# Inverse standard deviation of the gated branch's LayerNorm, by GpSimd pow in place of ScalarE Sqrt and VectorE reciprocal

## The chip, the cores and the metric

The kernel runs on the 8 cores of one Trainium2 chip. Each core runs the same program on its own share of the batch: 2048 prompt tokens and 128 decoder tokens, 2176 in all, as 17 tiles of 128 tokens. The time of a run is that of the slowest core, in microseconds (us). Five engines work side by side on a core, each on its own in-order queue: TensorE (PE; its weight loads are PEld), VectorE (DVE), ScalarE (ACT), GpSimd (POOL) and SyncE (SP), which here only starts transfers. They meet through semaphores that the program waits on by hand.

## The reference, cut to what matters

One decoder layer: a modulated RMSNorm and an input projection whose columns go to a state-space branch and to a gated branch, then a merge of both, an output projection and a convolutional feed-forward. The change lies in the gated branch:

```
def layer_norm(x, g, b):
    xc = xf - jnp.mean(xf, axis=-1, keepdims=True)
    y = xc * lax.rsqrt(jnp.mean(xc * xc, axis=-1, keepdims=True) + EPS)
    return (y * g + b).astype(x.dtype)

def gmlp_gate(u, v, ln_g, ln_b, w_sp, b_sp):        # u, v = gelu of 512 columns each
    v = layer_norm(v, ln_g, ln_b)
    ...
    s = einsum('hts,ncshd->ncthd', w, vc) + b_sp    # causal 128 x 128 mixing, 8 heads
    return u * s, v
```

## The kernel before, in words

The program is a chain of stages (front, state-space, gated branch, merge, output, feed-forward). Each stage is a block of its own in which every engine has its list of instructions, written out by hand in order; the next stage starts when all engines have left the block. The change touches only `stage_gm`, the gated branch.

In it a token tile t (0 to 16) goes through this chain. `s_...` are the semaphores.

- PE multiplies 8 pairs of 128x512 for v(t), L1055, into bank 2 or 4 of PSUM by turns; ACT applies gelu into `vg`, L1093.
- DVE takes the statistics (`bn_stats` L1127, `bn_aggr` L1132) and adds EPS to the variance, L1135. ACT takes the square root, L1097. DVE takes the reciprocal, L1140, and normalises `vg` in place, L1143.
- POOL multiplies by the gain, L1009, and adds the bias, L1011, into `vl`.
- ACT casts to bf16 into `vb`, L1103. PE mixes, L1067. DVE adds the mixing bias (L1153, in `stmp`) and multiplies with gelu(u) into `ygT`, L1160.

Gelu(u) is made for four tiles at a time: at every fourth tile PE first computes four groups q = 0 to 3 of u, L1049, into two banks by turns, so that group 2 waits for the gelu of group 0 (L1088). The last block has one tile, and its u groups have 128 columns.

The queues are skewed: at step s, PE does (u of the block, v(s), mix(s-3)), ACT does (gelu of u, gelu of v(s), root(s-1), cast(s-2)), DVE does (statistics(s), normalise(s-1), output(s-3)), and POOL goes tile by tile. `s_var` tells that variance + EPS is there, `s_sd` that the root is, `s_nrm` that the tile is normalised, `s_lb` that the bias is added.

ScalarE has its functions in tables; a switch of tables shows in the trace as ACT_TABLE_LOAD under the line of the instruction that needs it.

Of the kernel before, what the change touches and what calls it, by code (L numbers as in the profile page):

```python
# [10 lines left out]
AF = mybir.ActivationFunctionType  # L11
ALU = mybir.AluOpType
# [4 lines left out]
NT = 17  # L17
# [7 lines left out]
def cw(wdr):  # L25
    return wdr.rearrange("(k p) n -> p k n", p=128)
# [934 lines left out]
def stage_gm(nc, K):  # L961
    pb, ident, hT, ygT = K.pb, K.ident, K.hT, K.ygT
    with contextlib.ExitStack() as ph:
        def mk(name, shape, dt=F32):
            return ph.enter_context(nc.sbuf_tensor(name, list(shape), dt))
# [9 lines left out]
        vg = [mk("vg%d" % i, [128, 512]) for i in range(4)]  # L975
        vl = [mk("vl%d" % i, [128, 512]) for i in range(2)]
        vb = [mk("vb%d" % i, [128, 512], BF16) for i in range(2)]
        st6 = [mk("st6_%d" % i, [128, 6]) for i in range(3)]
        mv = [mk("mv%d" % i, [128, 2]) for i in range(3)]
        stmp = [mk("stmp%d" % i, [128, 4, 128]) for i in range(2)]  # L980
        s_w = K.sem("g_w_in")
        s_c = K.sem("g_const_in")
# [1 line left out]
        s_io = K.sem("g_iota"); s_b = K.sem("g_mask_step"); s_sps = K.sem("g_WS_psum"); s_WS = K.sem("g_WS")  # L984
        s_ups = K.sem("g_u_psum"); s_u = K.sem("g_u")
        s_vps = K.sem("g_v_psum"); s_vg = K.sem("g_v")
        s_ln = K.sem("g_ln_step"); s_var = K.sem("g_var"); s_sd = K.sem("g_sd"); s_nrm = K.sem("g_normed")
        s_lg = K.sem("g_ln_gain"); s_lb = K.sem("g_ln_rows"); s_vb = K.sem("g_vb"); s_sv = K.sem("g_sv_out")
        s_mps = K.sem("g_mix_psum"); s_mix = K.sem("g_mix"); s_yg = K.sem("g_yg")

        with nc.Block() as block:  # L991
            @block.gpsimd
            def _(e):
                e.dma_start(out=wGM[:, :, 0:512], in_=cw(K.win[:, 512:1024])).then_inc(s_w, 16)
                e.dma_start(out=wGM[:, :, 512:1024], in_=cw(K.win[:, 1024:1536])).then_inc(s_w, 16)
                K.load_mw(e, 0)
                K.load_mw(e, 1)
                e.iota(ti1[:], [[1, 16], [0, 8]], base=0, channel_multiplier=0).then_inc(s_io, 1)
                e.iota(ti2[:], [[0, 128]], base=0, channel_multiplier=1).then_inc(s_io, 1)
                e.iota(ti3[:], [[0, 16], [1, 8]], base=0, channel_multiplier=-1).then_inc(s_io, 1)  # L1000
                e.wait_ge(s_w32, 2)
                e.affine_select(WmT32[:], WmT32[:], [[0, 8], [1, 128]], ALU.is_ge, 0.0, base=0, channel_multiplier=-1).then_inc(s_msk, 1)
                e.wait_ge(s_c, 176)
                for t in range(NT):
                    l = vl[t % 2]
                    e.wait_ge(s_nrm, t + 1)
                    if t >= 2:
                        e.wait_ge(s_vb, t - 1)
                    e.tensor_tensor(l[:], vg[t % 4][:], lng_bc[:], ALU.mult).then_inc(s_lg, 1)  # L1009
                    e.wait_ge(s_lg, t + 1)  # L1010
                    e.tensor_tensor(l[:], l[:], lnb_bc[:], ALU.add).then_inc(s_lb, 1)  # L1011
# [59 lines left out]
            @block.scalar  # L1071
            def _(e):
                for bank in range(2):
                    e.wait_ge(s_wps, bank + 1)
                    e.copy(WmT32[:, bank * 4:(bank + 1) * 4, :], pb[bank][:].rearrange("p (h t) -> p h t", t=128)).then_inc(s_w32, 1)
                e.wait_ge(s_msk, 1)
                e.copy(WmT[:], WmT32[:]).then_inc(s_W, 1)
                for step in range(NT + 2):
                    t = step
                    if t < NT:  # L1080
                        bi = t // 4
                        tn = TBS[bi][1]
                        if t % 4 == 0:
                            if bi >= 2:
                                e.wait_ge(s_yg, 4 * (bi - 1))
                            for q in range(4):
                                e.wait_ge(s_ups, 4 * bi + q + 1)
                                e.activation(gu[bi % 2][:, q, 0:tn], pb[q % 2][:, 0:tn], AF.Gelu_apprx_tanh).then_inc(s_u, 1)  # L1088
                        vbank = 2 if t % 2 == 0 else 4
                        e.wait_ge(s_vps, t + 1)  # L1090
                        if t >= 4:
                            e.wait_ge(s_lg, t - 3)
                        e.activation(vg[t % 4][:], pb[vbank][:], AF.Gelu_apprx_tanh).then_inc(s_vg, 1)  # L1093
                    t = step - 1
                    if 0 <= t < NT:
                        e.wait_ge(s_var, t + 1)
                        e.activation(mv[t % 3][:, 1:2], mv[t % 3][:, 1:2], AF.Sqrt).then_inc(s_sd, 1)  # L1097
                    t = step - 2
                    if t >= 0:
                        e.wait_ge(s_lb, t + 1)  # L1100
                        if t >= 2:
                            e.wait_ge(s_mps, t - 1)
                        e.copy(vb[t % 2][:], vl[t % 2][:]).then_inc(s_vb, 1)  # L1103

            @block.vector
            def _(e):
                e.wait_ge(s_io, 3)
                e.tensor_single_scalar(ti2[:], ti2[:], 3, ALU.arith_shift_right).then_inc(s_b, 1)
                e.wait_ge(s_b, 1)
                e.tensor_tensor(bm8[:], ti1[:], ti2[:], ALU.is_equal).then_inc(s_b, 1)  # L1110
                e.tensor_single_scalar(E8[:], ti3[:], 0, ALU.is_equal).then_inc(s_b, 1)
                e.wait_ge(s_msk, 1)
                for h in range(8):
                    e.tensor_copy(A1[:, h, :].rearrange("p (n j) -> p n j", j=8),
                                  WmT32[0:8, h, 0:8].unsqueeze(1).to_broadcast([8, 16, 8])).then_inc(s_b, 1)
                e.wait_ge(s_b, 11)
                for h in range(8):
                    e.wait_ge(s_sps, h // 4 + 1)
                    e.tensor_tensor(WmS[:, h, :], pb[h // 4][:, (h % 4) * 128:(h % 4 + 1) * 128], bm8[:], ALU.mult).then_inc(s_WS, 1)
                e.wait_ge(s_c, 176)  # L1120
                ln = 0
                for step in range(NT + 3):
                    t = step
                    if t < NT:
                        s6, m = st6[t % 3], mv[t % 3]
                        e.wait_ge(s_vg, t + 1)
                        e.bn_stats(s6[:], vg[t % 4][:]).then_inc(s_ln, 1)  # L1127
                        ln += 1
                        e.wait_ge(s_ln, ln)
                        if t >= 3:  # L1130
                            e.wait_ge(s_nrm, t - 2)
                        e.bn_aggr(m[:], s6[:]).then_inc(s_ln, 1)  # L1132
                        ln += 1
                        e.wait_ge(s_ln, ln)
                        e.tensor_scalar(m[:, 1:2], m[:, 1:2], EPS, None, ALU.add).then_inc(s_var, 1)  # L1135
                    t = step - 1
                    if 0 <= t < NT:
                        m = mv[t % 3]
                        e.wait_ge(s_sd, t + 1)
                        e.reciprocal(m[:, 1:2], m[:, 1:2]).then_inc(s_ln, 1)  # L1140
                        ln += 1
                        e.wait_ge(s_ln, ln)
                        e.tensor_scalar(vg[t % 4][:], vg[t % 4][:], m[:, 0:1], m[:, 1:2], ALU.subtract, ALU.mult).then_inc(s_nrm, 1)  # L1143
                    t = step - 3
                    if t >= 0:
                        bi, tt = t // 4, t % 4
                        sbank = 3 if t % 2 == 0 else 5
                        stm = stmp[t % 2]
                        e.wait_ge(s_mps, t + 1)
                        if t >= 2:  # L1150
                            e.wait_ge(s_yg, t - 1)
                        if t < 16:
                            e.tensor_tensor(stm[:], pb[sbank][:].rearrange("p (a t) -> p a t", t=128), bsp[:], ALU.add).then_inc(s_mix, 1)  # L1153
                        else:
                            e.tensor_tensor(stm[:].rearrange("p a (n j) -> p a n j", j=8),
                                            pb[sbank][:].rearrange("p (a n j) -> p a n j", n=16, j=8),
                                            bsp[:, :, 0:8].unsqueeze(2).to_broadcast([128, 4, 16, 8]), ALU.add).then_inc(s_mix, 1)
                        e.wait_ge(s_mix, t + 1)
                        e.wait_ge(s_u, 4 * bi + 4)
                        e.tensor_tensor(ygT[:, :, t * 128:(t + 1) * 128], stm[:], gu[bi % 2][:, :, tt * 128:(tt + 1) * 128], ALU.mult).then_inc(s_yg, 1)  # L1160
# [790 lines left out]
```

## Time and profile before

| | us |
|---|---|
| median of 3 runs | 1395.97 |
| the runs | 1391.18, 1395.97, 1447.34 |
| span of the profiled execution (slowest core) | 1386.4 |
| PE busy in it | 1096.4 |
| DVE, ACT, POOL busy | 786.5, 550.2, 380.2 |
| gated branch, first u matmul to last `ygT` (446.9 to 559.8) | 113.0 |
| granted clock, die 0 and die 1 | 0.885, 0.882 |

Of the profiled execution the page gives the span, first to last instruction of its slowest core, and no separate run time. The span lies 4.8 us under the fastest of the three runs and 9.6 us under their median; that remainder is what lies around the span and the scatter of runs. A busy share over the whole span is a mean over stages with different limits, so the gated branch is read by itself below. PEclk and granted clock are shares of 2.4 GHz.

### The profile page before, as it was taken

What the parts mean: (1) busy time and instruction counts of PE and PEld (TensorE: products, weight loads), DVE (VectorE), ACT (ScalarE), POOL (GpSimd) and SP (SyncE); (2) the same over time, 40 slices, a digit from 0 to 9 for tenths busy, and PEclk for the clock granted to TensorE, in tenths of its full rate; (3) what the DMA queues carried; (4) which work ended last, traced back from release to release, by engine and by line L of the source; (5) the groups of instructions that cost most, each with busy time, mean ns of one, the idle gap of its engine ahead of it and who ended that gap; (6) DMA issues with size and microseconds to landing.
All of it is one profiled execution on the core that took longest, in us unless ns stands there. A gap on an engine that the chain in (4) does not pass through costs nothing. (4 is left out here: it accounts for less than half of the span.)

```text
span 1386.4 us, 18582 instructions; the slowest of 8 cores (1371.4 to 1386.4 us)
## 1 busy us (share of the span) xinstructions
PE 1096.4 (79%) x6174; PEld 566.8 (41%) x6174; DVE 786.5 (57%) x1352; ACT 550.2 (40%) x809; POOL 380.2 (27%) x331
## 2 busy tenths in 40 slices
PE   2677663674522875899999877998999999998997
PEld 2565441332211332444544333443444455554443
DVE  5663655455601365445545568576772289999322
ACT  3434432344320686333333345444441155555111
POOL 2000001202103354021110200675552255663122
PEclk9898865666565887899999999999999999999999
DMA  9641166315069100363360895899962277761132
GB/s 192 91 117 56 46 145 114 59 38 101 18 8 139 13 1 1 84 69 43 57 69 1 181 279 178 135 138 140 101 65 88 107 110 69 69 64 14 54 121 91
DMA packets 185778, 120.19 MB, mean 87 GB/s; under 512 B 130800, under 2 KB 171500, under 8 KB 185524
## 3 DMA queue, kind: packets, MB, share of 16 engines
q0 software_dynamic: 148336, 52.47, 35.1%
q1 hardware_dynamic: 37348, 66.53, 16.9%
q8 instruction: 51, 0.84, 0.2%
q14 instruction: 43, 0.35, 0.1%
HBM read 147.28 MB, written 23.61 MB: 123 GB/s over the span
## 5 line engine op out<-in xcount | busy, mean ns | idle before, releaser
L1610 PE MATMUL pp<-hT,gy_region 128*128 128x512 bf16 (+1 forms) x1408 | 311.8, 382 | 5.7 <-DMA gy_region<-w_up 4.1
L1610 PEld LDWEIGHTS pp<-hT,gy_region 128*128 128x128 bf16 x1408 | 136.7, 98 | 171.7 <-issue 12.2
L1622 PE MATMUL pp<-wdn,aT 128*128 128x512 bf16 x748 | 163.5, 382 | 2.3 <-DVEq L1796 2.3
L1514 POOL TENSOR_TENSOR aT<-Cg,Cv 128x1024 bf16<-128x1024 f32 (+1 forms) x44 | 103.4, 2349 | 72.3 <-DVE Cv L1726 40.2
L1622 PEld LDWEIGHTS pp<-wdn,aT 128*128 128x128 bf16 x748 | 73.5, 98 | 91.6 <-issue 4.9
L832 PE MATMUL pp<-uT,KC 128*128 128x272 bf16 x144 | 29.0, 341 | 72.1 <-ACT fin_p L881 67.9
L1526 POOL TENSOR_TENSOR x1t<-x1t,yt 128x512 f32<-128x512 f32 x34 | 43.0, 1265 | 133.2 <-DVE yt L1763 133.1
L1674 ACT ACTIVATE junk<-x1t 128x1024 bf16<-128x1024 f32 x17 | 18.0, 1056 | 148.3 <-POOL x1t L1526 148.3
L1647 ACT ACTIVATE Cv<-pp,bcv,wc 128x1024 f32<-128x1024 f32 (+1 forms) x44 | 52.8, 1199 | 52.5 <-PE pp L1610 52.3
L1188 POOL DMA_DIRECT2D gy_region<-w_up x44 | 41.2, 937 | 108.5 <-POOLq L1214 49.0
L1647 ACT ACTIVATE Cg<-pp,bcv,wc 128x1024 f32<-128x1024 f32 (+1 forms) x44 | 52.9, 1202 | 43.3 <-PE pp L1610 43.1
L1240 PE MATMUL pp<-hT,wga 128*128 128x512 bf16 (+1 forms) x320 | 67.0, 353 | 2.2 <-PEq L991 2.2
L1255 PE MATMUL pp<-hT,wgb 128*128 128x512 bf16 (+1 forms) x320 | 65.4, 347 | 0.0
L1367 PE MATMUL pp<-wo_gated,mergedT 128*128 128x512 bf16 x256 | 60.6, 393 | 1.7 <-PEq L1214 1.7
L1285 DVE SCALAR_TENSOR_TENSOR tB<-pp,bgl,tB 128x512 f32<-128x512 f32 (+1 forms) x40 | 26.8, 670 | 60.7 <-PE pp L1250 54.0
L273 PE MATMUL pp<-dg,xt 128*128 128x128 f32 x256 | 38.8, 323 | 22.9 <-ACT hT L368 16.1
L1763 DVE TENSOR_TENSOR yt<-pp,gf_bc 128x512 f32<-128x512 f32 x34 | 23.4, 688 | 56.7 <-PE pp L1622 54.3
L1663 ACT ACTIVATE Cg<-Cg 128x1024 f32<-128x1024 f32 (+1 forms) x44 | 46.1, 1049 | 21.3 <-DVE Cg L1726 20.3
L832 PEld LDWEIGHTS pp<-uT,KC 128*128 128x128 bf16 x144 | 13.6, 109 | 86.9 <-issue 83.8
L908 DVE TENSOR_TENSOR m<-Sr,Ec 128x256 f32<-128x256 f32 x16 | 6.9, 431 | 72.9 <-ACT Si L865 46.8
L273 PEld LDWEIGHTS pp<-dg,xt 128*128 128x128 f32 x256 | 38.0, 237 | 23.9 <-issue 23.6
L884 ACT ACTIVATE gy_region<-pp 128x272 bf16<-128x272 f32 x32 | 43.1, 1393 | 11.4 <-PE pp L836 11.2
(316 smaller groups left out, 2063.8 us busy)
## 6 DMA issues: line engine op xcount, KB each, us to landing
gy_region<-w_up POOLq DMA_DIRECT2D x88, 256.0 KB, 6.1
xt<-x SPq DMA_DIRECT2D x17, 512.0 KB, 7.7
xtB<-x SPq DMA_DIRECT2D x17, 512.0 KB, 5.7
x_scratch<-xtB SPq DMA_DIRECT2D x17, 512.0 KB, 5.7
x1t<-x_scratch SPq DMA_DIRECT2D x17, 512.0 KB, 3.3
y<-x1t SPq DMA_DIRECT2D x17, 512.0 KB, 2.6
wadB<-w_ada POOLq DMA_DIRECT2D x8, 1024.0 KB
wdn<-w_down POOLq DMA_DIRECT2D x8, 704.0 KB, 20.0
```

What stands on the lines that cost most here:

```text
L273: ins = e.matmul(pb[g % 3][:, tt * 128:(tt + 1) * 128], xt[t % NX][:, k * 128:(k + 1) * 128], dg[t % NX][:], start=True, stop=True)
L832: e.matmul(pb[bank][:, 0:NCH], KC[:, q, tau, :], uT[:, q, j - tau, :], start=(tau == 0), stop=False)
L884: e.activation(gy5T[:, q, :, j], pb[2 + j % 2][:, 0:NCH], AF.Gelu_apprx_tanh).then_inc(s_y, 1)
L1240: ins = e.matmul(pb[0][:, 0:tn], wga[r][:, k, :], hT[:, k, t0:t0 + tn], start=(k == 0), stop=(k == 7))
L1255: ins = e.matmul(pb[1][:, 0:tn], wgb[r][:, k, :], hT[:, k, t0:t0 + tn], start=(k == 0), stop=(k == 7))
L1367: ins = e.matmul(pb[2 * (t % 2) + h], mergedT[:, k, t * 128:(t + 1) * 128], w[:, k, h * 512:(h + 1) * 512], start=(k == 0), stop=(k == 7))
L1514: e.tensor_tensor(aT[:, i, 0:m], Cg[n % 2][:, 0:m], Cv[n % 2][:, 0:m], ALU.mult).then_inc(s_at, 1)
L1526: e.tensor_tensor(x1t[m % 2][:, sl], x1t[m % 2][:, sl], yt[:, sl], ALU.add).then_inc(s_yr, 1)
L1610: ins = e.matmul(ps[:, c0:c0 + n_], W[:, k, half, :], h2T[:, k, t0 + c0:t0 + c0 + n_], start=(k == 0), stop=(k == 7))
L1622: ins = e.matmul(ps[:, h * 512:(h + 1) * 512], aT[:, kc, loc:loc + 128], wdn[:, kc, h * 512:(h + 1) * 512], start=(kc == 0), stop=(kc == 21))
L1647: e.activation(C[:, 0:m], pp[at[un] % 4][:, halo:halo + m], AF.Identity, bias=bcv[:, c:c + 1], scale=wc[:, c, 2:3]).then_inc(s_tap, 1)
L1663: e.activation(Cg[n % 2][:, 0:m], Cg[n % 2][:, 0:m], AF.Gelu_apprx_tanh).then_inc(s_ge, 1)
```

## The change

POOL gets a tile `minus_half` of 128x1, filled once with -0.5, and a helper `root(t)` that computes rstd = (variance + EPS) ** -0.5 with one `tensor_tensor` of 128x1 into a tile of its own (three buffers). `root(0)` stands ahead of POOL's loop, and `root(t + 1)` ahead of the gain of tile t. ACT loses its Sqrt, DVE its reciprocal and the semaphore step behind it; the normalising instruction reads `rstd` in place of the second column of `mv`.

```
+        rstd = [mk("rstd%d" % i, [128, 1]) for i in range(3)]
+        nh = mk("minus_half", [128, 1])
...
+                e.memset(nh[:], -0.5).then_inc(s_nh, 1)
...
+                e.wait_ge(s_nh, 1)
+
+                def root(t):
+                    e.wait_ge(s_var, t + 1)
+                    if t >= 3:
+                        e.wait_ge(s_nrm, t - 2)
+                    e.tensor_tensor(rstd[t % 3][:], mv[t % 3][:, 1:2], nh[:], ALU.pow).then_inc(s_sd, 1)
+
+                root(0)
                 for t in range(NT):
+                    if t + 1 < NT:
+                        root(t + 1)
                     l = vl[t % 2]
                     e.wait_ge(s_nrm, t + 1)
...
-                    t = step - 1
-                    if 0 <= t < NT:
-                        e.wait_ge(s_var, t + 1)
-                        e.activation(mv[t % 3][:, 1:2], mv[t % 3][:, 1:2], AF.Sqrt).then_inc(s_sd, 1)
                     t = step - 2
...
                         e.wait_ge(s_sd, t + 1)
-                        e.reciprocal(m[:, 1:2], m[:, 1:2]).then_inc(s_ln, 1)
-                        ln += 1
-                        e.wait_ge(s_ln, ln)
-                        e.tensor_scalar(vg[t % 4][:], vg[t % 4][:], m[:, 0:1], m[:, 1:2], ALU.subtract, ALU.mult).then_inc(s_nrm, 1)
+                        e.tensor_scalar(vg[t % 4][:], vg[t % 4][:], m[:, 0:1], rstd[t % 3][:], ALU.subtract, ALU.mult).then_inc(s_nrm, 1)
```

On POOL, at the start of the loop of the gated branch, the rows before are these (`vl` is the tile with gain and bias, `vg` the normalised gelu):

```order
L1009 TENSOR_TENSOR vl0<-vg0,lng_bc 128x512
L1011 TENSOR_TENSOR vl0<-vl0,lnb_bc 128x512
L1009 TENSOR_TENSOR vl1<-vg1,lng_bc 128x512
L1011 TENSOR_TENSOR vl1<-vl1,lnb_bc 128x512
L1009 TENSOR_TENSOR vl0<-vg2,lng_bc 128x512
```

And of the changed kernel, at the same place on POOL:

```order
L1013 TENSOR_TENSOR rstd0<-mv0,minus_half 128x1
L1013 TENSOR_TENSOR rstd1<-mv1,minus_half 128x1
L1023 TENSOR_TENSOR vl0<-vg0,lng_bc 128x512
L1025 TENSOR_TENSOR vl0<-vl0,lnb_bc 128x512
L1013 TENSOR_TENSOR rstd2<-mv2,minus_half 128x1
L1023 TENSOR_TENSOR vl1<-vg1,lng_bc 128x512
```

The gain of tile t now stands behind the pow of tile t + 1, and so behind the variance of tile t + 1.

On DVE, one step in the middle of the stage, before:

```order
L1127 BN_STATS st6_1<-vg0 128x6
L1132 BN_AGGR mv1<-st6_1 128x2
L1135 TENSOR_SCALAR mv1<-mv1 128x1
L1140 RECIPROCAL mv0<-mv0 128x1
L1143 TENSOR_SCALAR vg3<-vg3,mv0 128x512
```

And the same step of the changed kernel:

```order
L1137 BN_STATS st6_1<-vg0 128x6
L1142 BN_AGGR mv1<-st6_1 128x2
L1145 TENSOR_SCALAR mv1<-mv1 128x1
L1150 TENSOR_SCALAR vg3<-vg3,mv0,rstd0 128x512
L1160 TENSOR_TENSOR stmp1<-pp2,bsp 128x512
L1167 TENSOR_TENSOR ygT<-stmp1,gu_blk0 128x4x128
```

The normalising instruction follows the variance directly; it was already one step behind the statistics of its own tile.

## Rows read from the trace of the kernel before

**Rows 1.** The page: the span, and the shares of the chain that ended last.

```profile
span 1386.4 us, 18582 instructions; the slowest of 8 cores (1371.4 to 1386.4 us)
PE 22%; DVE 8%; issue 4%; DMA 2%; ACT 0%; POOL 0%; DVEq 0%; POOLq 0%; SPq 0%; ACTq 0%
```

**Rows 2.** Windows of the gated branch, cut where DVE starts statistics 0, 4, 8, 12, 16.

```profile
core 7: us, PE busy (x) PEld busy (x) DVE busy (x) ACT busy (x) POOL busy (x), PEclk, DMA share, GB/s
458.80:479.27 20.47, 17.02 (x80) 7.19 (x78) 8.09 (x20) 14.29 (x20) 7.85 (x6) 0.83 0.00 0
479.27:502.01 22.74, 17.61 (x98) 7.44 (x96) 14.06 (x28) 18.02 (x25) 11.18 (x8) 0.92 0.00 1
502.01:525.14 23.13, 18.62 (x98) 7.66 (x96) 14.03 (x28) 18.06 (x25) 11.18 (x8) 0.85 0.00 1
525.14:547.57 22.43, 13.31 (x95) 6.83 (x92) 14.29 (x28) 16.79 (x25) 11.18 (x8) 0.77 0.00 1
547.57:560.00 12.43, 1.69 (x24) 1.13 (x24) 9.61 (x15) 3.25 (x6) 5.58 (x4) 0.62 0.06 22
```

**Rows 3.** Groups of ACT by line: name, count, busy us, mean ns, idle before.

```profile
L1097 ACT ACT_TABLE_LOAD x16 | 20.5, 1283 | 0.3
L1093 ACT ACT_TABLE_LOAD x11 | 14.1, 1283 | 0.2
L1088 ACT ACT_TABLE_LOAD x4 | 5.1, 1283 | 0.9 <-PE pp L1049 0.9
```

**Rows 4.** Timeline of ACT, third interval: start, length, instruction, idle before and its releaser.

```profile
513.93 0.60 ACT L1093 ACTIVATE vg<-pp 128x512 f32<-128x512 f32 x1
514.55 1.28 ACT L1097 ACT_TABLE_LOAD   x1
515.84 0.20 ACT L1097 ACTIVATE mv<-mv 128x1 f32<-128x1 f32 x1
516.00 0.62 ACT L1103 CAST vb<-vl 128x512 bf16<-128x512 f32 x1
...
518.21 1.08 ACT L1088 ACTIVATE gu_blk<-pp 128x512 f32<-128x512 f32 x2
```

**Rows 5.** Timeline of DVE: one step without a wait, and a late normalise.

```profile
510.66 0.68 DVE L1127 BATCH_NORM_STATS2 st<-vg 128x6 f32<-128x512 f32 x1
...
511.90 0.16 DVE L1140 RECIPROCAL mv<-mv 128x1 f32<-128x1 f32 x1
512.18 0.55 DVE L1143 TENSOR_SCALAR vg<-vg,mv 128x512 f32<-128x512 f32 x1
...
514.66 0.68 DVE L1127 BATCH_NORM_STATS2 st<-vg 128x6 f32<-128x512 f32 x1
...
552.10 1.22 DVE L1143 TENSOR_SCALAR vg<-vg,mv 128x512 f32<-128x512 f32 x1
```

**Rows 6.** Timeline of POOL: gain and bias of a tile, and the bias at 551 us.

```profile
485.82 1.27 POOL L1009 TENSOR_TENSOR vl<-vg,lng_bc 128x512 f32<-128x512 f32 x1 [1.07 <-DVE vg L1143]
487.23 1.53 POOL L1011 TENSOR_TENSOR vl<-vl,lnb_bc 128x512 f32<-128x512 f32 x1
...
551.52 1.52 POOL L1011 TENSOR_TENSOR vl<-vl,lnb_bc 128x512 f32<-128x512 f32 x1
```

**Rows 7.** Timeline of PE: the u groups of the second, fourth and last block.

```profile
467.20 9.49 PE L1049 MATMUL pp<-hT,wGM 128*128 128x512 bf16 x32
...
513.44 5.12 PE L1049 MATMUL pp<-hT,wGM 128*128 128x512 bf16 x16
518.95 3.61 PE L1049 MATMUL pp<-hT,wGM 128*128 128x512 bf16 x16 [0.39 <-ACT gu_blk L1088]
...
541.44 1.87 PE L1049 MATMUL pp<-hT,wGM 128*128 128x128 bf16 x16 [3.85 <-ACT gu_blk L1088]
```

**Rows 8.** Groups of POOL by form, feed-forward stage: name, count, busy us, mean ns.

```profile
L1514 POOL TENSOR_TENSOR aT<-Cg,Cv 128x1018 bf16<-128x1018 f32 x22 | 51.6, 2344 | 40.2 <-DVE Cv L1726 40.2
...
L1518 POOL TENSOR_TENSOR aT<-Sg,Sv 128x134 bf16<-128x134 f32 x22 | 10.7, 486 | 3.7 <-ACT Sg L1667 3.5
```

More of the change, by code:

```diff
@@ L986, in stage_gm @@
         s_vps = K.sem("g_v_psum"); s_vg = K.sem("g_v")
-        s_ln = K.sem("g_ln_step"); s_var = K.sem("g_var"); s_sd = K.sem("g_sd"); s_nrm = K.sem("g_normed")
+        s_ln = K.sem("g_ln_step"); s_var = K.sem("g_var"); s_sd = K.sem("g_rstd"); s_nh = K.sem("g_minus_half"); s_nrm = K.sem("g_normed")
         s_lg = K.sem("g_ln_gain"); s_lb = K.sem("g_ln_rows"); s_vb = K.sem("g_vb"); s_sv = K.sem("g_sv_out")
```

## The prediction

> **What bounds the kernel now.** I read the page first. Its chain of waits accounts for 36% of the span in all, nearly all PE and DVE of the late stages [rows 1], and never enters the gated branch, so this stage has to be read alone. As every stage starts when all engines have left the one before, and the windows of this stage show almost no transfer beside it [rows 2], a microsecond taken out of it should come out of the kernel.
>
> The windows cut the stage where DVE starts the statistics of tiles 0, 4, 8, 12 and 16: 20.47, 22.74, 23.13 and 22.43 us, and 12.43 us for the last tile and the drain [rows 2]. In a middle interval PE is busy 17.6 to 18.6 us, ACT 18.0, DVE 14.0, POOL 11.2: nobody is full, so what sets the length is a loop through several engines. The groups of ACT show 16 + 11 + 4 = 31 table loads of 1.283 us, 39.7 us in 113 [rows 3]: gelu and Sqrt alternate, and each tile pays two. The timeline of ACT shows how they stand: gelu ends at 514.53, load, root at 515.84, cast at 516.00, and the two first gelus of u only at 518.21, with the next load between [rows 4]. PE's third group of u starts at 518.95, released by that gelu [rows 7]. DVE's step without a wait takes 514.66 - 510.66 = 4.00 us [rows 5], about the pace of an ACT step with two loads (2 x 1.28 + 0.60 + 0.20 + 0.62 = 3.98, rows 3 and 4).
>
> So ACT and DVE pace the tiles together, and the loads before u's gelus stretch the turn from one block to the next.
>
> **The change, part by part.** *Removed on ACT:* 31 loads and 17 roots, 39.7 + 17 x 0.2 = 43 us of work. That is not the gain: once they are gone DVE's pace comes up at once. *Removed on DVE:* the reciprocal with the step behind it, 512.18 - 511.90 = 0.28 us a tile [rows 5], so a step of 3.72. *Moved:* the root no longer sits in ACT's queue between gelu and cast; it sits in POOL's, ahead of the previous tile's gain. *Added on POOL:* one memset, long before the loop and hidden by POOL's idle time, and 17 pows of 128x1. With them the gain of tile t waits for the variance of tile t + 1; DVE's queue already puts the normalise of tile t behind those statistics, so the new wait costs at most the pow, minus the 0.55 us that the normalise takes beside it.
>
> *Price p of a pow.* The trace has none. From below: POOL's elementwise rows take 2344 ns for 1018 columns and 486 ns for 134 [rows 8], 2.10 ns a column, which leaves 486 - 134 x 2.10 = 0.20 us for one column of a plain operation. From above: 2.34 us, its longest ordinary row, as if the power were worth a thousand columns. I take 0.5 us, near the 134-column row, because one column is a single pass and only the function is dear.
>
> Walk of a middle interval, from the start T of the statistics of tile 4b: two DVE steps 2 x 3.72 = 7.44; statistics, variance and slot of tile 4b + 2, 511.90 - 510.66 = 1.24; normalise of 4b + 1, 0.55 [rows 5]; handover 0.14; gain and bias 487.23 + 1.53 - 485.82 = 2.94 [rows 6]; handover and cast 0.10 + 0.62, gelu of u group 0 0.60 [rows 4], handover 0.14. Group 2 of u starts at T + 13.8. From there to the next statistics the trace has 525.14 - 518.95 = 6.19 [rows 2, 7]. Together 20.0 us. It saves 2.7 and 3.1 us in the two middle intervals. The fourth has small u groups: 13.8 + (547.57 - 541.44 = 6.13) [rows 2, 7] = 19.9, saves 2.5. The first is bound by PE, whose 32 u matmuls run through in 9.49 us [rows 7]; only their start comes earlier, by some 0.5. The drain loses its loads but hangs on two gain and bias pairs of POOL: 0.7. Sum 9.5 us.
>
> POOL itself allows it: with p in the ring the path is variance 1.14, then three times (p + 2.94), then 0.72 + 0.74 + 6.19, together 17.6 + 3p, which passes 20.0 at p = 0.8 and the old 22.7 to 23.1 at p = 1.75.
>
> *Taken off:* in the third interval 16 u matmuls took 5.12 us where the next 16 took 3.61 [rows 7], at a granted clock of 0.85 for the interval [rows 2], between the levels 1.2 and 2.4 GHz. Group 0 could then start at T + 9.9, end late at T + 15.0, and cost 1.2 us of the saving in one interval. Some of the normalise's slowdown (below) may show too. 9.5 - 1.2 - 0.3 = 8 us.
>
> The sum is made against the span of 1386.4, giving 1378. The median of the shown runs lies 9.6 us above that span, so the time I forecast is 1396 - 8 = **1388 us**.
>
> The page "ScalarE: Activation LUTs" of the Trainium skill (section "What ACT_TABLE_LOAD costs") puts a switch at about 2.66 us, a load of 1.28 and a drain of 1.38; by it the ACT work removed would be 31 x 2.66 = 82 us. The trace has the load's 1.283, but from load to root only 1.29 [rows 4] and no room for the drain, so the sum goes by the trace.
>
> **The rivals.**
>
> *A. The pow is dear.* Nothing in the trace speaks for or against. At p = 2.34 an interval is 17.6 + 7.0 = 24.6 us: +1.9 and +1.5 in the middle ones, +2.2 in the fourth, +1.4 in the first, +1.0 in the drain: 8 us slower, 1404. It decides from p = 1.75 on, at 13 us for each further microsecond (three pows in each of four intervals and one in the drain); slower by 2%, 28 us, takes p = 1.75 + 28/13 = 3.9. This is the case that ends slower.
>
> *B. DVE and POOL get in each other's way.* For: a normalise beside POOL's bias took 1.22 us where it takes 0.55 otherwise [rows 5, 6]. With POOL no longer idle while DVE normalises, each could lose 0.67 us; three stand on the path of an interval, 2.0 us. Of 9.5 there remain 9.5 - 4 x 2.0 = 1.5 us: 1394. Against: the pow reads two columns, and gain and bias of earlier tiles should be over by then. The page "GPSIMD Engine Reference" of the Trainium skill (section "Key points") says the two engines share interfaces to SBUF and contend when DVE has two SBUF inputs or a two-port mode; by that rule, the row at 552.10 is what to expect of every overlap.
>
> *C. PE stays warm.* The low level of the clock costs 9.49 - 2 x 3.61 = 2.3 us in the second block's u and 1.5 in the fourth's [rows 7]. If the shorter idle times keep the clock at 2.4 GHz, gain 9.5 + 3.8 = 13 us: 1383.
>
> *D. Nothing happens,* because ACT still switches tables or the turn of a block hangs on something that I misread: 1396. The remaining functions are gelu and copies, and copies between gelus carry no load in rows 4, so I give it little.
>
> **How the numbers follow.** Forecast 0.55 (its own range 1384 to 1392), A 0.18, B 0.13, C 0.10, D 0.04. All but the far end of A lie within 2% (28 us), which is about what a measurement of this kernel can tell from no change. Faster by over 2% would need 28 us out of a stage of 113 in which DVE alone has 17 steps of 3.72: 0.02. Slower by over 2% is A at p over 3.9: 0.05. Within 2%: 0.93. The range runs from 1377, case C with the 5 us by which the fastest run shown lies under the median taken off, to 1405, case A at its upper bound.
>
> **What the changed profile would show.** No ACT_TABLE_LOAD between the first gelu and the merge stage; a DVE step of 3.7 us within a block; intervals between statistics 4, 8, 12, 16 near 20 us and the stage near 104; the pow row on POOL at 0.3 to 0.8 us, and POOL's idle time before the gain still released by DVE's normalise. Wrong would be: pow rows over 1.7 us with DVE waiting for POOL (A); normalise rows of 1.2 us in most tiles (B); intervals of 20 us with u groups of 16 matmuls all at 3.6 (C, if the first interval shrinks as well); a shorter stage but an unchanged span, which would mean that the next stage starts on something else.

## The result, and the profile after

| | before | after |
|---|---|---|
| median of 5 runs, us | 1392.3 | 1380.5 |
| span of the profiled execution, us | 1386.4 (core 7) | 1380.2 (core 2) |
| ratio of the undisturbed runs | 1 | 0.9936, interval 0.9914 to 0.9959 |
| gated branch on the slowest core, us | 113.0 | 104.4 |
| the same, mean of the traces of the 8 cores, us | 111.8 | 102.8 |

The changed kernel is faster by 0.64%, some 9 us (6 to 12 by the interval); the ratio leaves out runs in which the cores of one die had a lower granted clock than the others. The forecast was 8 us less. The median of 1380.5 lies 7.5 us under the 1388 forecast: 3.7 us because before's median over 5 runs is lower than over the 3 shown, and 3.8 because the two medians lie 11.8 us apart and not 8. The gated branch alone is 9.0 us shorter in the mean of the eight cores, which agrees with the ratio.

The windows of the changed kernel, on core 2, cut at the same five starts of statistics as in [rows 2]; the columns are as there.

```profile
455.86:476.21 20.35, 17.27 (x80) 7.24 (x79) 8.13 (x18) 6.02 (x11) 10.28 (x10) 0.83 0.00 0
476.21:496.74 20.53, 17.42 (x98) 7.24 (x96) 13.92 (x24) 6.88 (x13) 13.86 (x12) 0.92 0.00 1
496.74:517.27 20.53, 17.45 (x98) 7.26 (x96) 13.92 (x24) 6.87 (x13) 13.85 (x12) 0.92 0.01 2
517.27:536.29 19.02, 13.23 (x95) 6.61 (x92) 13.92 (x24) 5.54 (x13) 13.86 (x12) 0.82 0.00 1
536.29:548.20 11.91, 1.69 (x24) 1.13 (x24) 9.66 (x13) 1.65 (x3) 6.24 (x5) 0.70 0.06 22
```

Against 20.47, 22.74, 23.13, 22.43 and 12.43 us (the last to 12.27, the end of the last ygT). ACT's busy time in a middle interval falls from 18.0 to 6.9 us, that of POOL rises from 11.2 to 13.9, and DVE's falls only from 14.06 to 13.92, although four reciprocals of 0.16 us are gone. That last number is the surprise of this trace.

ACT has no table load left between the first one of the stage and the merge stage. Its groups of loads in the changed kernel, near the stage:

```profile
L1089 ACT ACT_TABLE_LOAD x1 | 1.3, 1283 | 39.3 <-PE pp L1042 39.3
L1277 ACT ACT_TABLE_LOAD x1 | 1.3, 1283 | 6.7 <-PE pp L1247 6.7
```

Those of [rows 3] are gone. The new row and its neighbours, groups of POOL in the changed kernel:

```profile
L1025 POOL TENSOR_TENSOR vl<-vl,lnb_bc 128x512 f32<-128x512 f32 x17 | 25.4, 1496 | 2.4
L1023 POOL TENSOR_TENSOR vl<-vg,lng_bc 128x512 f32<-128x512 f32 x17 | 21.4, 1262 | 0.5 <-DVE vg L1150 0.5
L1013 POOL TENSOR_TENSOR rstd<-mv,minus_half 128x1 f32<-128x1 f32 x17 | 11.7, 689 | 46.4 <-DVE mv L1145 46.4
```

A pow of one column takes 0.69 us in the mean: 0.70 beside a normalise, as in nearly all its rows, and 0.54 where nothing runs beside it. POOL's idle time has moved from the gain (66.6 us before, waiting for the normalise) to the pow, waiting for the variance.

And one step on DVE and on POOL, timelines of the changed kernel, to be read against [rows 5, 6]:

```profile
480.13 0.68 DVE L1137 BATCH_NORM_STATS2 st<-vg 128x6 f32<-128x512 f32 x1
...
481.38 0.55 DVE L1150 TENSOR_SCALAR vg<-vg,mv,rstd 128x512 f32<-128x512 f32 x1
481.84 0.69 DVE L1160 TENSOR_TENSOR stmp<-pp,bsp 128x512 f32<-128x512 f32 x1
482.70 1.42 DVE L1167 TENSOR_TENSOR ygT<-stmp,gu_blk 128x512 bf16<-128x512 f32 x1 [0.17 <-DVE stmp L1160]
484.04 0.68 DVE L1137 BATCH_NORM_STATS2 st<-vg 128x6 f32<-128x512 f32 x1
```

```profile
462.33 0.54 POOL L1013 TENSOR_TENSOR rstd<-mv,minus_half 128x1 f32<-128x1 f32 x1
...
481.63 0.70 POOL L1013 TENSOR_TENSOR rstd<-mv,minus_half 128x1 f32<-128x1 f32 x1 [0.30 <-DVE mv L1145]
482.31 1.26 POOL L1023 TENSOR_TENSOR vl<-vg,lng_bc 128x512 f32<-128x512 f32 x1
483.71 1.53 POOL L1025 TENSOR_TENSOR vl<-vl,lnb_bc 128x512 f32<-128x512 f32 x1
485.54 0.70 POOL L1013 TENSOR_TENSOR rstd<-mv,minus_half 128x1 f32<-128x1 f32 x1 [0.30 <-DVE mv L1145]
```

DVE's step is 484.04 - 480.13 = 3.91 us, not 3.72: the reciprocal's 0.28 us is gone, but ygT takes 1.42 us where it took 1.25. It overlaps POOL's gain, which runs to 483.57; ygT ends at 484.12, 0.55 us later. The kernel before has the same picture with ygT 0.17 us shorter, in the timelines of DVE and of POOL:

```profile
513.49 1.25 DVE L1160 TENSOR_TENSOR ygT<-stmp,gu_blk 128x512 bf16<-128x512 f32 x1 [0.17 <-DVE stmp L1153]
```

```profile
512.93 1.27 POOL L1009 TENSOR_TENSOR vl<-vg,lng_bc 128x512 f32<-128x512 f32 x1 [1.06 <-DVE vg L1143]
```

### The profile page after: what moved, and what is told of

It reads as the page before. It is cut to its first block and busy times, and to the rows that moved or that the text cites. A ratio compares the mean times of both kernels' runs of the same rounds, so it can differ in the third digit from the quotient of the medians.

```text
span 1380.2 us, 18533 instructions; the slowest of 8 cores (1363.6 to 1380.2 us)
## 1 busy us (share of the span) xinstructions
PE 1088.2 (79%) x6174; PEld 564.3 (41%) x6174; DVE 784.6 (57%) x1335; ACT 504.6 (37%) x761; POOL 392.0 (28%) x349
## 5 line engine op out<-in xcount | busy, mean ns | idle before, releaser
L1670 ACT ACTIVATE Cg<-Cg 128x1024 f32<-128x1024 f32 (+1 forms) x44 | 46.2, 1049 | 26.3 <-DVE Cg L1733 24.7
L1724 DVE SCALAR_TENSOR_TENSOR Cg<-pp,wc,Cg 128x1023 f32<-128x1023 f32 x22 | 28.2, 1282 | 35.6 <-ACT Cg L1654 35.6
```

The costliest lines, as they stand in the source:

```text
L1670: e.activation(Cg[n % 2][:, 0:m], Cg[n % 2][:, 0:m], AF.Gelu_apprx_tanh).then_inc(s_ge, 1)
```

## The experiments

Lengths of intervals are those between the starts of statistics 4, 8 and 12, the two middle ones; stage lengths are means of the eight cores' traces. Ratios are to the kernel before, with the 95% interval behind them.

**1. A plain operation in place of the pow.** The inverse deviation is not computed.

```
-  e.tensor_tensor(rstd[t % 3][:], mv[t % 3][:, 1:2], nh[:], ALU.pow)
+  e.tensor_tensor(rstd[t % 3][:], mv[t % 3][:, 1:2], nh[:], ALU.mult)
```

> The changed kernel with the operation of the 128x1 instruction on GpSimd turned from pow into mult (the inverse deviation is then not computed). Theory (the pow of tile t + 1 stands ahead of the gain of tile t and costs its length): the instruction falls from 0.70 us to about 0.2 us, the gain starts 0.37 us earlier behind the normalise, an interval between statistics falls from 20.53 to about 20.1 or, if the slower ygT rows (1.42 us) come from the shifted phase of GpSimd, to 19.8. The kernel gains 1 to 2.5 us more, ratio to before about 0.992. Rival (an instruction of GpSimd costs its dispatch whatever it computes): the row stays near 0.6 to 0.7 us, ratio as for the change, 0.9936.

Measured: ratio 0.9928 (0.9897 to 0.9958); the row takes 0.34 us; DVE's step is 3.74 us with ygT back at 1.25, the intervals are 20.03 us on six of the eight cores, the stage 101.1. Timelines of POOL and of DVE, mult in place of the pow:

```profile
467.33 0.18 POOL L1013 TENSOR_TENSOR rstd<-mv,minus_half 128x1 f32<-128x1 f32 x1
...
484.88 0.34 POOL L1013 TENSOR_TENSOR rstd<-mv,minus_half 128x1 f32<-128x1 f32 x1 [0.30 <-DVE mv L1145]
485.39 1.26 POOL L1023 TENSOR_TENSOR vl<-vg,lng_bc 128x512 f32<-128x512 f32 x1 [0.16 <-ACT vb L1113]
```

```profile
484.63 0.55 DVE L1150 TENSOR_SCALAR vg<-vg,mv,rstd 128x512 f32<-128x512 f32 x1
```

The mult takes 0.18 us with nothing beside it (467.33) and 0.34 beside a normalise that started 0.25 us earlier. The pow of the changed kernel takes 0.54 and 0.70 in the same two positions. Both lose 0.16 us to the normalise, which keeps its 0.55. So the floor of 0.20 us for one column was right, and the 0.5 for the pow nearly so; what the prediction lacked is this wait. In the step all of the difference on ygT (0.17) is got back: the mult ends at 485.22, and the gain now starts 0.21 us behind the end of the normalise (485.18), no longer behind the 128x1 instruction. Over the stage it is 1.7 us, less than this ratio can tell from the change.

The third interval of the other two cores (4 and 5) is 21.8 us; on core 4 its 32 matmuls of u ran in 8.93 us, at a granted clock of 0.84 for the interval (0.91 in the one before). In the changed kernel no core has this in a middle interval.

**2 and 3. The pow twice and four times.**

```
+  e.tensor_tensor(rx[:, 3 * t + 0:3 * t + 1], mv[t % 3][:, 1:2], nh[:], ALU.pow)   # once, or three times
   e.tensor_tensor(rstd[t % 3][:], mv[t % 3][:, 1:2], nh[:], ALU.pow)
```

> The changed kernel with each pow done twice, the first into a column that nobody reads. Theory (GpSimd has 0.30 us of slack a step, beyond that three pows lie on the path of an interval): an interval grows by 3 x 0.7 - 2 x 0.3 = 1.5 us to 22.0, four intervals and the drain give 6.7 us more than the change, about 1387 us, ratio to before 0.9984. Rival (the pow lies beside VectorE's work and is hidden): an interval stays at 20.5 and the ratio at 0.9936.

> The changed kernel with each pow done four times, 2.8 us in all. Theory: an interval of 20.5 + 3 x 2.1 - 0.6 = 26.2 us, 25 us more than the change over four intervals and the drain, about 1405 us, ratio to before 1.011: slower than before, which is the case called A in the prediction. Rival (hidden, or back to back pows overlap): the ratio stays under 1.003.

Measured: twice, ratio 0.999 (0.9963 to 1.0018), intervals 21.95 and 22.78, stage 108.5; four times, ratio 1.0069 (1.0044 to 1.0094), intervals 24.7 to 25.9, stage 119.4. The pow is not hidden, and POOL's length does turn the change into a loss: rival A is a true mechanism. Four times came out shorter than worked, 26.2 us, for two reasons. The four pows take 2.5 us up to the gain in most tiles, not 2.8: the one that meets a normalise or ygT takes 0.70 or 1.0, the others 0.54. And the bias, which now meets no ygT, takes 1.26 us and not 1.53. That makes 26.2 - 3 x 0.28 - 3 x 0.27 = 24.6, where five cores measured 24.7. Twice came out as worked, 22.0, because two changes cancel: the second pow is 0.16 us cheaper and the bias 0.27, but the gain is 0.44 longer, as shown next. The 22.78 us is a matter of where the slow matmuls fall. On core 1 the granted clock is 0.92 and 0.93 in the two intervals, but in that of 21.95 the 8 matmuls of a v take 3.18 us (1.90 elsewhere) and the halves of u 3.63 and 3.61, and in that of 22.78 v takes 1.90 and the 32 of u 8.77. A slow v is hidden, a slow u is not: it is the late u group for which the prediction took 1.2 us off, at 0.8.

The kernel with two pows also shows the other half of the surprise. Timelines of DVE and of POOL, pow done twice:

```profile
487.03 1.64 DVE L1152 TENSOR_SCALAR vg<-vg,mv,rstd 128x512 f32<-128x512 f32 x1
488.59 0.68 DVE L1162 TENSOR_TENSOR stmp<-pp,bsp 128x512 f32<-128x512 f32 x1
489.44 0.69 DVE L1169 TENSOR_TENSOR ygT<-stmp,gu_blk 128x512 bf16<-128x512 f32 x1 [0.17 <-DVE stmp L1162]
```

```profile
487.12 1.26 POOL L1027 TENSOR_TENSOR vl<-vl,lnb_bc 128x512 f32<-128x512 f32 x1
488.34 0.73 POOL L1014 TENSOR_TENSOR rx<-mv,minus_half 128x1 f32<-128x1 f32 x1
489.05 0.54 POOL L1015 TENSOR_TENSOR rstd<-mv,minus_half 128x1 f32<-128x1 f32 x1
489.56 1.70 POOL L1025 TENSOR_TENSOR vl<-vg,lng_bc 128x512 f32<-128x512 f32 x1
```

Here ygT starts 0.12 us ahead of the gain and takes 0.69 us; the gain, which takes 1.26 elsewhere, takes 1.70. The normalise meets the bias and ends 0.29 us after it, 1.64 us long where it is 0.55 alone, although its record begins 0.09 us ahead of the bias's; by how much one has to be first, these rows do not settle.

**4. The table loads alone.** The kernel before, with the root turned into a copy at its old place on ScalarE (the root is not computed), reciprocal kept.

```
-  e.activation(mv[t % 3][:, 1:2], mv[t % 3][:, 1:2], AF.Sqrt)
+  e.activation(mv[t % 3][:, 1:2], mv[t % 3][:, 1:2], AF.Identity)
```

> The kernel before with the Sqrt on ScalarE turned into Identity at its old place (the root is then not computed): no table switch, but root's place on ScalarE and VectorE's reciprocal stay. Theory (the table loads are nearly all of the gain): VectorE's step is 4.00 us, an interval 20.6 to 20.9 us, the stage 105 to 106 us long where it was 113.0 before and 104.4 after, ratio to before 0.9945. Rival (the gain comes from taking root and reciprocal off ScalarE and VectorE, with the loads hidden): intervals stay over 22 us, ratio over 0.998.

Measured: intervals 20.83 and 21.18 us on seven cores, stage 104.8: the 31 loads account for 7.0 of the 9.0 us. The ratio is 0.9973 (0.9955 to 0.9991), which leaves the forecast 0.9945 just outside; the stage's 7 us would be 0.5%, and the ratio shows 0.27%. On seven cores the middle intervals repeat to 0.02 us, so I go by them for the stage. That the whole kernel shows less stays open.

**5. The reciprocal back on VectorE**, with pow(0.5) on GpSimd.

```
-  e.memset(nh[:], -0.5)
+  e.memset(nh[:], 0.5)
...
+  e.reciprocal(rstd[t % 3][:], rstd[t % 3][:]).then_inc(s_ln, 1)
```

> The changed kernel with pow(0.5) on GpSimd and the reciprocal left on VectorE, as before the change. Theory (the reciprocal costs its slot of 0.28 us a step, three of them on the path of an interval): interval 20.54 + 0.84 = 21.4 us, stage 3.4 us longer than after, ratio to before about 0.996. Rival (VectorE's lengthened ygT rows give the slot back, since the overlap with GpSimd shifts): interval unchanged at 20.5 to 20.8, ratio 0.994.

Measured: ratio 0.9923 (0.9888 to 0.9958), whose upper end lies just under the 0.996 of the theory; intervals 20.83 and 21.17 us on seven cores, stage 103.5, ygT 1.25 us, DVE's step 4.01. The reciprocal costs 0.28 us of slot and holds the normalise back by as much, so that the pow, 0.60 us here, is over 0.03 us behind the end of the normalise and the gain does not wait for it. ygT then meets the gain 0.17 us later in its course and is 0.17 us shorter. Net 0.10 us a step. The rival had the mechanism right, but the intervals lie above its 20.5 to 20.8. They equal those of experiment 4 to 0.01 us: whether the root sits on ScalarE without a load or on GpSimd makes no difference to them.

**6. The pow behind the bias**, not ahead of the gain.

```
-                    if t + 1 < NT:
-                        root(t + 1)
                     l = vl[t % 2]
...
                     e.tensor_tensor(l[:], l[:], lnb_bc[:], ALU.add).then_inc(s_lb, 1)
+                    if t + 1 < NT:
+                        root(t + 1)
```

> The changed kernel with the pow of tile t + 1 behind the bias of tile t, not ahead of its gain. Theory (normalise t, gain, bias, pow t + 1, normalise t + 1 become one ring of 0.55 + 0.14 + 2.94 + 0.70 + 0.10 = 4.4 us): VectorE's step is 4.4 us, an interval 21.5 us, about 4 us more than the change in all, ratio to before about 0.9965. Rival (the place of the pow does not matter as long as GpSimd has slack): ratio 0.9936.

Measured: ratio 0.9919 (0.9882 to 0.9956), which cannot be told from the change and leaves the forecast 0.9965 outside; intervals 21.15 and 21.95 us (in the other order on two cores), stage 105.9. DVE's step is 4.30 us where 4.4 was worked out, except the first of each block, 3.75. The ring is there, but worth 0.6 us in an interval: the 21.95 holds 0.8 us of slow u matmuls besides, 8.45 to 8.77 us for the 32, as in experiment 2. That the mean of the two is the 21.5 of the forecast is chance. The stage is 3.1 us longer than the change's. The pow waits for no normalise here and takes 0.54 us.

**7. Who holds whom up.** GpSimd's gain on 128 of 512 columns (the other columns take no gain), the bias read from vg.

```
-  e.tensor_tensor(l[:], vg[t % 4][:], lng_bc[:], ALU.mult)
+  e.tensor_tensor(l[:, 0:128], vg[t % 4][:, 0:128], lng_bc[:, 0:128], ALU.mult)
...
-  e.tensor_tensor(l[:], l[:], lnb_bc[:], ALU.add)
+  e.tensor_tensor(l[:], vg[t % 4][:], lnb_bc[:], ALU.add)
```

(ScalarE's wait for a free vg goes by the bias accordingly.)

> The changed kernel with the gain done on 128 of the 512 columns only (the other columns take no gain) and the bias read straight from vg, so that GpSimd's gain is about 0.5 us long where it was 1.26. Theory (a VectorE instruction with two SBUF inputs that meets a running GpSimd tensor_tensor stands until that one ends and finishes 0.55 us after it, and the one that comes first keeps the way): ygT starts 0.39 us after the gain, finds it almost done, and takes 0.69 us although the bias starts inside it, the bias is lengthened instead, and VectorE's step falls from 3.91 to 3.2 us. An interval falls by 2 x 0.73 + 0.77 = 2.2 us to about 18.3, ratio to before about 0.987. Rival (both engines share the way and each goes slower while they overlap): ygT still takes 1.1 us or more because the bias now overlaps it, the step stays at 3.6 us or more.

Measured: ratio 0.9857 (0.9803 to 0.9912); DVE's step 3.19 us, intervals 18.6 us (the first of the two 19.2 on five cores), stage 93.1. The timeline of DVE and that of POOL, one step of this kernel:

```profile
488.70 0.69 DVE L1160 TENSOR_TENSOR stmp<-pp,bsp 128x512 f32<-128x512 f32 x1
489.56 0.69 DVE L1167 TENSOR_TENSOR ygT<-stmp,gu_blk 128x512 bf16<-128x512 f32 x1 [0.17 <-DVE stmp L1160]
```

```profile
489.16 0.45 POOL L1023 TENSOR_TENSOR vl<-vg,lng_bc 128x128 f32<-128x128 f32 x1
489.75 1.63 POOL L1025 TENSOR_TENSOR vl<-vg,lnb_bc 128x512 f32<-128x512 f32 x1
```

The bias runs beside ygT for 0.5 us and ygT keeps its 0.69; the bias pays, 1.63 us where one that meets no ygT takes 1.26 (487.12 in the kernel with two pows). The first one has the way and the second waits; slowing down together is ruled out. The change itself, run beside this one:

> The changed kernel once more, beside the one with the short gain, so that both stand against the same runs of before. All theories: interval 20.5 us, ygT 1.42 us, ratio to before 0.9936 within its interval of 0.991 to 0.996.

Measured: 0.9926 (0.9894 to 0.9957), intervals 20.53 to 20.55 on all cores.

**8 and 9. The u groups spread over the tiles**, on the changed kernel and on the kernel before. The edit in short (`ugroup` and `ugelu` stand for the matmuls and the gelu of one group):

```
-  if t % 4 == 0:                          # tensor: four u groups ahead of tile 4b
-      for q in range(4): ...
+  if t == 0:
+      for q in range(4): ugroup(0, q)
   ... v(t) ...
+  if bi + 1 < 5:
+      ugroup(bi + 1, t % 4)               # one group of the next block behind each v
...
+  if bi + 1 < 5:
+      ugelu(bi + 1, t % 4)                # scalar: its gelu behind that of v
...
-  gu = [mk("gu_blk%d" % i, [128, 4, 512]) for i in range(2)]
+  gu = [mk("gu_blk%d" % i, [128, 4, 512]) for i in range(3)]
```

> The changed kernel with the u groups of the next block spread over the tiles of this one: at each tile TensorE does v, one u group of the next block, then the mix; ScalarE does gelu of v, gelu of that u group, then the cast; gu_blk has three buffers. The first block's u stays at the start. Theory (each block turn waits for normalise, gain, bias and cast of tile 4b + 1 before the third u group can start, 4.8 us of VectorE idle): with u spread, VectorE's step of 3.91 us sets the pace, four steps make an interval of 15.7 to 16.2 us where it is 20.5. TensorE needs 1.73 + 1.73 + 0.35 = 3.8 us a step at full clock. The stage falls by some 14 us to about 90, ratio to before about 0.983 to 0.985. Rival (TensorE becomes the bound, at the low clock or by its order): intervals of 18 us or more, ratio over 0.988.

> The same spreading applied to the kernel before, with Sqrt, table loads and reciprocal as they were. Theory (without the turn of a block ScalarE's queue is the bound: 0.60 + 1.28 + 0.20 + 0.62 + 1.28 + 0.60 = 4.6 us a tile): intervals of 18.4 us, the stage about 97 to 99 us, ratio to before about 0.989; the pow is then worth 2.4 us an interval or more, about 9 us, as much as without spreading. Rival (the table loads hide behind VectorE's step of 4.0 us): intervals of 16 to 16.5 us, and both spread kernels take the same time.

Measured: on the changed kernel ratio 0.9791 (0.9756 to 0.9825), stage 84.4 us; on the kernel before 0.9849 (0.9811 to 0.9886), stage 94.3. Both gained more than the 0.983 to 0.985 and the 0.989 expected. Windows at the same starts of statistics, first of the spread kernel with pow (core 5), then of the spread kernel with Sqrt (core 6):

```profile
479.93:495.57 15.64, 15.64 (x98) 6.95 (x96) 13.83 (x25) 6.82 (x12) 13.84 (x13) 1.00 0.00 0
495.57:511.20 15.63, 15.63 (x109) 7.25 (x108) 13.82 (x25) 7.08 (x13) 13.86 (x13) 1.00 0.01 3
```

```profile
481.13:498.82 17.69, 15.80 (x98) 6.97 (x96) 14.01 (x30) 17.46 (x25) 11.21 (x9) 1.00 0.00 0
498.82:516.75 17.93, 14.62 (x98) 6.80 (x97) 14.00 (x29) 17.54 (x26) 11.20 (x9) 1.00 0.01 1
```

With pow an interval is four of DVE's steps of 3.91 us, 15.64, DVE starting each without a wait, and PE is busy throughout at 2.4 GHz (granted clock 1.00 where it was 0.92). As neither waits for the other, which of the two sets the pace is not shown by itself; the step is the 3.91 us that DVE has without spreading. With Sqrt ACT is busy 17.5 of 17.8 us: it is now the bound, at 4.42 us a tile. The sum of 4.6 took each instruction at full length; back to back they overlap by about 0.1 us, as the timeline of ACT in the spread kernel with Sqrt shows:

```profile
491.33 0.20 ACT L1111 ACTIVATE mv<-mv 128x1 f32<-128x1 f32 x1
491.44 0.60 ACT L1117 CAST vb<-vl 128x512 bf16<-128x512 f32 x1
492.06 1.28 ACT L1105 ACT_TABLE_LOAD   x1
493.35 0.60 ACT L1105 ACTIVATE vg<-pp 128x512 f32<-128x512 f32 x1
493.85 0.59 ACT L1091 ACTIVATE gu_blk<-pp 128x512 f32<-128x512 f32 x1
```

The spread kernel with pow is faster than both kernels of this case, by 2.1% against before (1.75 to 2.4). The pow is worth 94.3 - 84.4 = 9.9 us of stage here, and 9.0 without spreading.

## Why the prediction came out, point by point

**The bound was read rightly.** The gated branch was a loop through ACT, DVE, POOL and PE with nobody full; experiment 4 gives 7.0 us of stage back by removing nothing but table loads, far from the 43 us of ACT work that the change removes. The next limit, DVE's own step, came up at once, as said.

**The walk of a middle interval** said 20.0 us and measured 20.53, alike on all eight cores. Two of its terms were mis-sized, both small. The pow was put at 0.5 us and takes 0.69, so that the gain of tile 4b + 1 starts 0.37 us behind the end of the normalise (485.84, gain at 486.21), where 0.14 was put: + 0.23. The DVE step was put at 3.72 and takes 3.91, twice in the walk: + 0.38. The other handovers took back 0.04, and 0.04 lies in the rounding of 19.96 to 20.0. Both misses have one cause, as experiment 1 shows: with an instruction short enough to hide beside the normalise, the step is 3.74 us and the interval 20.03. From the first u gelu's release on, the 6.19 us of the trace before held to the hundredth: 496.74 - 490.55.

**The step that failed is the new wait on the pow, which the sum put at nothing.** The prediction let the pow run beside the normalise and charged "at most the pow, minus the 0.55 us that the normalise takes beside it", which is nothing at p = 0.5. But the two do not run freely side by side. From the end of the variance (V) the way by the normalise reaches the gain at V + 0.71, that by the pow at V + 0.21 + 0.70 = V + 0.91 as the rows are long, and V + 0.89 as the gain starts: 0.54 of the 0.70 is the pow, 0.16 is its wait for the normalise. So the gain starts 0.18 us late, ygT ends a fixed time behind the gain, and the next step starts with ygT's end. Of the reciprocal's 0.28 us a tile 0.09 was left (4.00 to 3.91). The runs take this apart: with the reciprocal and no late gain the step is 4.01 us (experiment 5), without both 3.74 (experiment 1), with the pow in the gain's way 3.91. The reciprocal was priced right; the pow's wait, 0.17, was missing.

This is rival B's mechanism, the contention of DVE and POOL, in a place where B did not look for it. B had the normalise pay, 0.67 us each time; in a step that row stays at 0.55, and the pow beside it pays 0.16. The rest of it appears at ygT, which I had taken over from the trace before at its 1.25 us without asking why it was not the 0.69 that the last one of the stage takes. The pattern in every trace of this case: a DVE instruction that meets a running gain or bias ends a fixed time after it, 0.55 us for ygT and 0.28 for the normalise. In the trace before, ygT at 513.49 meets the gain that runs to 514.20 and ends at 514.74; in the changed one it meets it 0.17 us earlier in the gain's course, and waits 0.17 us longer. So the pow, which lies ahead of the gain, sets DVE's step: variance, 0.21, pow 0.68, gain 1.26, then 0.47 to the next statistics, and 1.29 to its variance, together 3.91. With the mult the same sum goes by the normalise: 0.50, 0.21, 1.26, 0.48, 1.29, together 3.74. Experiment 7 removes the overlap of ygT and gain and gets 3.19. The page "GPSIMD Engine Reference" of the Trainium skill (section "Key points") names two kinds of DVE instruction, two SBUF inputs and two-port mode, as those that contend with GpSimd. The trace agrees for ygT, which has two inputs in SBUF: 1.42 us for 0.69; the statistics, with one, and the mixing bias, with one of two in PSUM, keep 0.68 beside POOL. The normalise, one tensor in SBUF, contends too; its mode does not show in a trace. In all of them it is a wait for the other's instruction and not a slowdown.

**The first interval, the fourth and the clock.** Of the clock I took 1.2 us off for late u groups in the third interval. The mechanism is real, at 0.8 us with two pows (experiment 2) and 1.8 with the mult on two cores, but in the changed kernel the 16 matmuls ran in 3.63 us and nothing was lost. Nor was anything gained: rival C had booked 1.5 us for these matmuls, but the interval, 20.53 us, is that of the second, since the walk goes by the third group. In the first interval I gave 0.5 us. Core 2 against core 7 of before it was 0.12; core by core it was 2.3 to 3.2 on four, 0.8 and 0.4 on two, and 0.5 and 0.6 us lost on two. Timeline of PE on core 7 of the changed kernel, against 9.49 us in [rows 7] and 9.73 on core 2:

```profile
459.97 7.08 PE L1063 MATMUL pp<-hT,wGM 128*128 128x512 bf16 x32
```

With these matmuls at full clock the first interval is 17.5 us, on core 2 with 9.73 it is 20.35. That is rival C's mechanism on four of the eight cores, and not on the slowest. The clock alone does not give it: before, cores 1, 4 and 5 ran this u at full clock too, 3.63 and 3.61 us for its halves, and took 19.75 us, as the second half waited for ACT. Whether the shorter idle times keep the clock up is not shown. The fourth interval saved 3.4 us on core 2 where 2.5 was said, again in the v matmuls at the higher clock (2.49 us where they took 3.62).

The near hit of the sum is in part luck. In means over the eight cores the five stretches saved 1.4, 2.2, 2.5, 2.7 and 0.35 us, together 9.1; the sum had 0.5, 2.7, 3.1, 2.5 and 0.7, and took 1.5 off. The middle intervals were put 0.5 and 0.6 us too favourably and the drain 0.35, the first interval 0.9 too carefully, and the 1.5 taken off cost nothing.

**What the changed profile was to show.** The table loads are gone and the pow lies within its 0.3 to 0.8 us. The DVE step of 3.7 us is 3.91, the intervals are 20.5 and not 20.0, the stage on the slowest core is the 104 forecast. POOL's idle time was to be still released by the normalise; it is released by the variance, ahead of the pow, which is the missed wait again.

**The rivals.** A was a factor of 2.3 in the pow's price away: at four pows the kernel is 0.7% slower than before. I had the decision at 1.75 us. Two pows take 0.73 + 0.54 = 1.27 us and give a stage of 108.5 us, four take 2.5 and give 119.4; the 111.8 of before lies on the line between them at 1.6 us. That D did not come shows in the table loads, all gone, and in the stage.

**The part that outlasts the stage.** Each stage starts when the last engine leaves the one before, and nothing is given back at the seam: the merge stage's first matmuls follow the last ygT by 0.5 us in both kernels (560.32 - 559.84, and 548.68 - 548.20). Further on the traces are less clear. From the last ygT to the end the mean of the eight cores is 823.8 us before and 826.4 after, so the mean span falls by 6.2 us and not by 9.0. No run of this case changes that stretch, and over the twelve traces it goes from 823.8 to 829.1, so 2.6 us can be scatter of single executions; whether a part of the saving is given back there stays open.

## What to carry to other kernels

Two functions of different tables that alternate on ScalarE cost 2 x 1.28 us a round, but what they are worth is the distance to the next limit, here 9 of 43 us; walk the loop with the cover gone before counting the loads. An instruction moved to GpSimd is not hidden because VectorE is busy beside it: ask whether the VectorE instruction there makes it wait. When a two-input VectorE instruction stands in a trace at nearly twice its shortest row, look at what GpSimd runs beside it: the order in which the two start decides who pays, and a new instruction ahead of GpSimd's can move the wait without touching VectorE's list. And where all engines are idle part of each round, rearranging the turn (here 2.1% together with the pow) can be worth more than shortening any one instruction.

## What the runs showed of the hardware that was not expected

- GpSimd's pow of a 128x1 tile takes 0.54 us with nothing in its way, a mult of the same shape 0.18, as the slope of its large rows had suggested (0.20). Beside a VectorE normalise that started 0.25 us earlier both take 0.16 us more (0.70 and 0.34), and a pow that starts beside a running ygT took 0.98 to 1.00 in the kernel with four pows.
- VectorE and GpSimd exclude each other for nearly whole instructions: ygT ends 0.55 us after the gain in the kernel before, in the changed one, and with the mult; it takes 0.69 us and lengthens GpSimd's instruction to 1.6 or 1.7 us when it is first. Between ygT and an instruction of GpSimd the second is lengthened by the overlap less 0.13 to 0.15 us, whichever it is: ygT by 0.56 and 0.73 for overlaps of 0.71 and 0.87, GpSimd's bias by 0.37 for 0.50, its gain by 0.44 for 0.57.
- Which of two that start together has the way is not settled: a normalise 0.09 us ahead of the bias waited (two pows), one 0.02 us behind the pow did not (experiment 5, 0.55 us).
- With PE never idle in the spread kernel the granted clock stayed at 1.00 in its middle intervals, where it was 0.92 and 0.85 before [rows 2].
